# Order of the delta rule's first products, the slots of the third stage, and unread products on TensorE

**Profiler page.** The page is one execution under the profiler, slowest core; times in us unless marked ns, Lnnn a source line. Parts: engine busy times, 40 slices in busy tenths (PEclk is TensorE's granted clock), DMA queues, the critical chain, the costliest instruction groups (busy, mean ns, idle before and its releaser), DMA issues. The chain is left out here.

```text
span 1847.2 us, 25549 instructions
## 1 busy us (share of the span) xinstructions
PE 1729.3 (94%) x10304; PEld 1278.5 (69%) x10304; DVE 962.7 (52%) x1789; ACT 655.4 (35%) x1102; POOL 229.1 (12%) x217
## 2 busy tenths in 40 slices
PE   7999999999999989999999979999899999899986
PEld 7787876699887644999888754443499897544433
DVE  1185653688541554787456653232267767433323
ACT  1026223467530324666346431111144464311101
POOL 0000000164111130353003202000000200100000
PEclk9999999999999989999999989999989999899998
DMA  7422187446434485455334649999834555799994
GB/s 295 155 92 92 65 307 268 169 163 228 171 137 159 183 358 210 170 216 189 139 144 183 241 187 420 420 420 420 343 133 149 198 205 199 311 420 420 420 420 178
DMA packets 51851, 443.02 MB, mean 240 GB/s; under 512 B 5900, under 2 KB 6160, under 8 KB 9104
## 3 DMA queue, kind: packets, MB, share of 16 engines
q1 hardware_dynamic: 47664, 426.79, 59.1%
q0 software_dynamic: 2480, 8.92, 1.4%
q10 hardware_dynamic: 1584, 5.61, 0.8%
HBM read 440.25 MB, written 1.05 MB: 239 GB/s over the span
## 5 line engine op out<-in xcount | busy, mean ns | idle before, releaser
L82 PE MATMUL ps<-ringx,arena 128*64 128x512 f32 x1056 | 276.9, 594 | 11.2 <-DMA ringx<-in_mu 4.1
L88 ACT ACTIVATE arena<-ps 128x384 f32<-128x384 f32 (+5 forms) x233 | 101.6, 436 | 500.2 <-PE ps L82 305.7
L82 PE MATMUL ps<-xsplit_f,wsplit_f 128*128 128x256 f32 x2112 | 258.6, 286 | 4.1 <-ACT xsplit_f L88 4.1
L82 PEld LDWEIGHTS ps<-xsplit_f,wsplit_f 128*128 128x128 f32 x2112 | 258.2, 195 | 4.7 <-ACT xsplit_f L88 4.7
L82 PE MATMUL ps<-ring,arena 128*64 128x512 f32 (+1 forms) x704 | 228.4, 597 | 8.1 <-DMA ring<-in_mu 7.8
L91 DVE TENSOR_TENSOR wsplit_f<-ring,wsplit_f 128x1024 fp32r<-128x1024 f32 x132 | 180.6, 1372 | 70.3 <-ACT wsplit_f L88 70.3
L82 PEld LDWEIGHTS ps<-ringx,arena 128*64 128x64 f32 x1056 | 88.9, 137 | 174.6 <-issue 154.1
L82 PE MATMUL ps<-xTs,ring 128*128 128x256 f32 (+1 forms) x960 | 188.8, 356 | 5.7 <-DVE arena L91 3.8
L82 PEld LDWEIGHTS ps<-xTs,ring 128*128 128x128 f32 x960 | 163.4, 194 | 27.8 <-issue 5.8
L88 ACT ACTIVATE wsplit_f<-ring 128x1024 fp32r<-128x1024 f32 x132 | 138.2, 1051 | 57.8 <-PE ps L82 56.5
L91 DVE TENSOR_TENSOR ringlo<-ring,ringhi 128x1024 fp32r<-128x1024 f32 x88 | 120.4, 1384 | 59.0 <-ACT ringhi L88 58.7
(11 more groups left out here) (186 smaller groups left out, 2417.6 us busy)
## 6 DMA issues: line engine op xcount, KB each, us to landing
ring<-in_ada SPq DMA_DIRECT2D x24, 2048.0 KB, 8.3
ring<-in_wu SPq DMA_DIRECT2D x22, 2048.0 KB, 8.1
ringx<-in_mg SPq DMA_DIRECT2D x44, 1024.0 KB, 21.8
ringx<-in_mu SPq DMA_DIRECT2D x44, 1024.0 KB, 24.9
ringx<-in_md SPq DMA_DIRECT2D x44, 1024.0 KB, 26.1
ring<-in_md SPq DMA_DIRECT2D x24, 1024.0 KB, 25.6
ring<-in_mg SPq DMA_DIRECT2D x24, 1024.0 KB, 21.4
ring<-in_mu SPq DMA_DIRECT2D x24, 1024.0 KB, 24.1
```

The source lines that it names most:

```text
L82: return self.e.matmul(o, l, r, start=start, stop=stop, skip_group_check=True)
L88: return self.e.activation(o, i, f, **k)
```

**Old kernel.**

- time, median of 3 runs: 1854.35 us (1853.68 to 1856.28)
- the profiled execution's own time: 1848.91 us, span 1847.2 us
- mean granted clock of TensorE: 0.971 of full speed
- TensorE busy: 1729.3 us (94%)
- VectorE, ScalarE, GpSimd busy: 962.7 us (52%), 655.4 us (35%), 229.1 us (12%)
- DMA: 443.02 MB, mean 240 GB/s
- longest waits of TensorE in total: for VectorE's layer norm (`xs`) 19.9 us in 5 waits; for ScalarE 11.2 us in 9; for the first constants by DMA 10.7 us in 1

**Reference program.**

```python
def first_block(x, rel_bias, ...):
    h = x
    for layer in range(DEPTH):
        i = layer // 2
        if layer % 2 == 0:
            mix = even_mixer(h, rel_bias, w_in_even[i], ...)
        else:
            mix = odd_mixer(h, rel_bias, w_in_odd[i], ...)
        h = layer_norm(DEEPNORM_ALPHA * h + mix, ln_g[layer, 0], ln_b[layer, 0])
        ffn = conv_ffn(h, ffn_w_up[layer], ...)
        h = layer_norm(DEEPNORM_ALPHA * h + ffn, ln_g[layer, 1], ln_b[layer, 1])
    return h

def second_block(x, c, positions, ada_w, ada_b, ...):
    for i in range(DEPTH):
        shift, scale, gate = adaln_params(c, ada_w[i, 0], ada_b[i, 0])
        h = x * (1.0 + scale) + shift
        if i % N_MIXERS == 0:
            y = stick_breaking_attention(h, sb_w_in[i // 2], sb_w_out[i // 2])
        else:
            y = retention(h, positions, ret_w_in[i // 2], ret_gn_g[i // 2], ret_w_out[i // 2])
        x = layer_norm_2(DEEPNORM_ALPHA_2 * x + (1.0 + gate) * y, ln_g[i, 0], ln_b[i, 0])
        shift, scale, gate = adaln_params(c, ada_w[i, 1], ada_b[i, 1])
        h = x * (1.0 + scale) + shift
        y = grouped_moe(h, router_w, router_b, moe_w_gate[i], moe_w_up[i], moe_w_down[i])
        x = layer_norm_2(DEEPNORM_ALPHA_2 * x + (1.0 + gate) * y, ln_g[i, 1], ln_b[i, 1])
    return x
```

**Modification.**

1. The names ("ada", 2, 2) and ("wov", 1) exchange their places in the order of loads and their slots: ("ada", 2, 2) now takes slot 2 and is loaded first, ("wov", 1) takes slot 0.
2. VectorE makes `LT` in the order 1, 2, 3, 0.
3. TensorE makes products that nobody reads, into the bank that comes next in turn: 28 of 128 columns at the start, and of 256 columns 2 after each half's transposes ahead of either FFN; in each mixture of experts 6 between the halves' transposes, 3 ahead of the gate's products, 2 ahead of the counts, 3 ahead of the first gather and 2 after the ninth pair; and 9 ahead of the retention.

```diff
-    out += [("wo", 0), ("wo", 1), ("wo", 2), ("wov", 0), ("wo", 3)] + ada[:2] + [("wov", 1)] + ada[2:]
+    out += [("wo", 0), ("wo", 1), ("wo", 2), ("wov", 0), ("wo", 3)] + ada[:3] + [("wov", 1)] + ada[3:]
...
-ELSEWHERE = {("wov", 1): 2, ("ada", 2, 2): 0}
+ELSEWHERE = {("ada", 2, 2): 2, ("wov", 1): 0}
...
+    idle = kc[:, kat["rot"][0]:kat["rot"][0] + 256]
...
-            if before is not None:
+            if before is not None and before[0] != "warm":
                 t.wait_ge(*ps.emptied(before))
             return ap
...
+        def warm(count, w=None, ring=R8):
+
+            b = bank("warm", t.n, ring=ring)
+            ps.turn[ring] -= 1
+            for _ in range(count):
+                if w is None:
+                    mm(b[:, 0:256], ident, idle, True, True)
+                else:
+                    mm(b[:, 0:128], w, w, True, True)
...
-        def x_transposed(n):
+        def x_transposed(n, between=(2, 2)):
             for h in range(2):
                 turn_x(n, h)
+                if between[h]:
+                    warm(between[h])
...
         def even():
+            t.wait_ge(*g("ones"))
+            warm(28, ones[:, :])
             first_tiles(0, ("we", 6), "qb")
...
         def moe(l):
             n, m = 5 + 2 * l, M[l]
-            x_transposed(n)
+            x_transposed(n, (6, 0))
...
             r.then_inc(s_pe, t.did("rt", n))
+            warm(3)
             gate_row(1 + 2 * l, m.gk, a)
+            warm(2, ring=(0, 1, 2, 3))
             sl = m.qs[:, 0:32]
             t.wait_ge(*v("sl", n))
...
+            warm(3, ring=MOE_BANKS)
             first_gather()
             way_back(0)
             span(0, 9)
+            warm(2, ring=MOE_BANKS)
...
         def ret():
+            warm(9, ring=MOE_BANKS)
             first_tiles(6, ("wr", 0), "pr", Q.xT)
...
-                        for i in range(4):
+
+                        for i in (1, 2, 3, 0):
                             v.wait_ge(*a("gdDT", i))
                             v.wait_ge(*t("gdb", i))
                             tt(E.u[i]["LT"], E.u[i]["DT"], ps("gdb", i)[:, 0:384], ALU.mult).then_inc(s_dve, v.did("free", "gdb", i))
...
-        g.memset(ones[:, :], 1.0).then_inc(s_pool, g.did())
+        g.memset(ones[:, :], 1.0).then_inc(s_pool, g.did("ones"))
```

**Forecast.** TensorE was taken to set the time; 4.5 + 2.5 + 4 + 2 + 1.5 = 14.5 us, cut to 12 us off 1854.35 us, gives 1842 us, 8 times in 10 between 1834 and 1851 us.

**Outcome.** Change in run time: -1.2%.

The changed kernel takes 1828.75 us (median of 4 runs, 1827.97 to 1831.43) against 1854.01 us for the kernel before (4 runs, 1847.52 to 1856.28). The ratio is 0.9876, with a 95% interval of 0.9857 to 0.9895: 1.24% faster, by the ratio 23.0 us (19.5 to 26.5). The profiled execution's span fell from 1847.2 to 1827.4 us.

What follows compares the result with a forecast made beforehand.

Steps and rivals of the forecast that it cites:

- Delta rule: At 180 to 190 us TensorE idles 3.84 us for a bank; VectorE need not wait for unit 0 first: 2.5 us.
- Slots: Third stage: the fifth ada piece's 2.66 us wait and the half clock behind it should go: 4.5 us, later waits remaining.
- Unread products at the start, the experts and the FFNs: Products in TensorE's gaps: 1.5 us at the start, 2 us per mixture of experts, 1 us per FFN.
- Nothing at the retention: Ahead of the retention: nine products end long before the 7.02 us gap does, so no gain.
- 2.5 us taken off because some products would fail to hold the clock: Whole kernel: the 14.5 us sum was cut to 12 us, as some products would fail to hold the clock.
- The doubt: At the unread products: whether idle time left still drops the clock was open; if it falls, about 1861 us.

**Why the prediction missed.**

The kernel became faster, as forecast, but by 23.0 us (19.5 to 26.5 by the ratio, 25.3 us by the medians) where 12 us were said. The cause is the sum of three gains of like size on TensorE, which is busy 94% of the time: with VectorE's new order of `LT` alone the kernel took 7.2 us less (4.8 to 9.6), with the exchange of loads and slots alone 6.3 us less (3.7 to 8.9), and with the unread products alone 7.2 us less (4.1 to 10.4); the two orders together took 12.6 us off, and the products bring the changed kernel the remaining 10.4 us or so. All three act on one thing: the orders remove idle time of TensorE with the half clock behind it, and the products keep or bring back the full clock where idle time stays. Alone the three add up to 20.7 us, which the intervals allow beside 23.0 us.

- **Delta rule, counted as 2.5 us: the term that was most mis-sized.** The mechanism was right: VectorE no longer waits for the unit that is served last. But of the four units TensorE was waiting for the PSUM bank of unit 1, with which ScalarE was done at 178.98 us while VectorE began only at 184.66 us. With VectorE's order turned, this bank came free 6.7 us after the 48 products ahead of the wait began, where it had been 12.8 us, so all 3.84 us of the wait went and not a part of it, and with it the half clock behind, 5.39 us against 3.62 us for 16 records. The trace shows 5.8 us at this place.
- **Slots, counted as 4.5 us: borne out.** Alone they gave 6.3 us with an interval that holds 4.5. The load of the fifth of the weight pieces ("ada") that TensorE waited for now starts 9.8 us before the fourth piece's products (637.66 against 647.43 us), ahead of the second half of the projection "vd" as forecast, where it started just after them (650.37 against 650.27 us). The 2.66 us wait went, new waits of 1.73 and 1.25 us for later pieces came, and the piece that took 3.64 us behind the wait took 1.92 us. The 6.8 us given for that half of "vd" do not follow from the eight products at twice 0.21 us named for it, which make 3.4 us; the trace has 7.13 us, as 16 records.
- **Unread products at the start, the experts and the FFNs, counted as 1.5, 4 and 2 us: the start right, the experts too low, the FFNs wrong.** The start gave 1.7 us. The first experts' part became 2.6 us shorter, and the last part, from the second experts on, 3.6 us, so 6.2 us where 4 were said. The FFNs gave nothing clear: the first took 195.27 us with products and 196.15 and 195.27 us in two kernels without any. The clock did hold there (1.00 instead of 0.83 over 10 us), but VectorE's split of x released the second group of products 12.9 us after the transposes all the same, and TensorE waited 0.78 us for it instead of 0.17 us.
- **Nothing at the retention: wrong.** The step said that nine products end long before a gap of 7.02 us does. They were priced at 0.21 us, the time of one record; a product in float32 is two records and takes about 0.46 us at full clock. After 2.27 us of idle time they ran for 5.81 us, up to the transposes, in part at half clock: it read 0.50 from 1324 to 1326 us, but 1.00 again from 1328 us. So the transposes and what follows ran at full clock, and the stretch from the first to the second half's transposes fell from 11.03 us to 8.15 us. With these nine left out of the changed kernel it was 11.48 us.
- **2.5 us taken off because some products would fail to hold the clock: wrong.** At the experts and at the retention the real work ran at full clock after them, with up to 1.58 us of idle time left behind them. That 2.5 us is near the 2 us that the FFNs did not give is chance. The doubt itself was sound: products of a quarter of the width at the same places left the clock at half, and the kernel became 4.6 us slower than before.

With the measured sizes in place of the counted ones, 5.8 for the delta rule at its place in the trace, 6.3 for the slots and 10.8 for the products (1.7 + 2.6 + 2.9 + 3.6 by the parts of the span), the sum is 22.9 us, beside the 23.0 us measured. That it comes so close is luck: 6.3 us is from runs (3.7 to 8.9) and the rest from one pair of traces, whose spans differ by 19.8 us, as other stretches at half clock differ between them too.

Eight transposes took 1.97 us after an idle gap of 4.16 us and 1.04 us without one. The Trainium skill describes this in TensorE: Matmul & The Clock Gate, section "HAM oscillation — how this bites in real kernels": a kernel that waits between its bursts drops to half rate in each wait and starts each burst slow. This case's trace agrees where the gap was 4.16 us, at the border to the first experts; behind the 1.58 us left there in the changed kernel the clock stayed full.

**What to carry to other kernels.**

Price a wait of TensorE with the half clock behind it: here 3.84 us of waiting cost 5.8 us. Where a consumer serves several buffers, let it go through them in the order in which they are filled, and look whose buffer the bottleneck asks for first. Filling a gap that cannot be removed with unread products can pay, if the clock is up when the real work starts and they end about when it is ready: count their time from the records in the trace, and test the width, since narrow ones at the same places cost time. It pays nothing where another engine releases the next work anyway, as VectorE did in the FFNs.

**What the runs showed of the hardware that was not expected.**

Narrow products were not shorter. At the start 56 records of 32 columns took 12.15 us, and in the changed kernel 56 of 128 columns took 8.63 us: the narrow ones ran throughout at 0.22 us each, and the transposes behind them at half clock (1.95 us), where the wide ones left them at full clock (1.09 us). The weight loads (PEld in the row below) were busy as long as the narrow products, 8.93 us of 10 us; whether they set that pace, no run separates. The profile's clock column does not show this: it prints 1.00 for that stretch of the kernel with narrow products:

```profile
0.00:10.00 10.00, 8.93 (x42) 8.93 (x43) 0.24 (x4) 0.00 (x0) 0.60 (x7) 1.00 0.78 297
```

The Trainium skill warns in TensorE: Matmul & The Clock Gate, section "Seeing it yourself", that single clock events of a trace should not be fully trusted. This stretch agrees: the durations showed what the column did not.

The clock also fell in the even mixer without a wait of TensorE, in some traces and not in others. Stretches of the kernel with the order of LT alone:

```profile
80.00:90.00 10.00, 10.00 (x40) 7.72 (x41) 2.62 (x12) 1.48 (x7) 0.00 (x0) 0.58 0.57 211
90.00:100.00 10.00, 10.00 (x41) 8.32 (x40) 8.54 (x17) 2.92 (x7) 0.00 (x0) 0.74 0.00 1
```

Its timeline of TensorE there, where the clock fell while these products ran:

```profile
79.04 4.47 PE L82 MATMUL ps<-cp_sb,xTs 128*128 128x12 f32 x32
83.35 3.76 PE L82 MATMUL ps<-arena,kc_sb 128*128 128x512 f32 x4
...
105.29 3.62 PE L82 MATMUL ps<-xTs,ring 128*128 128x256 f32 x16
```

In the trace of the kernel before, the same 32 products of 12 columns took 3.64 us and the four behind them 1.96 us, and the clock read 1.00. From the first of these rows to the last it was 26.25 us, against 20.52 us in the kernel before, so the half clock cost 5.7 us. It was 26.3 us in three of the eight traces (the order of LT alone, the slots alone, the changed kernel without the products ahead of the retention), 21.3 us in two (the changed kernel, the products alone) and 20.5 us in the other three. The kernels with one order alone have the same code up to there as the kernel before, so this is no effect of the edits; why it comes and goes, no run here shows. It may be one source of the spread of the kernel before, 1845.99 to 1857.42 us in 31 runs; its one trace cannot show that.
